# One block of a two-block model: a recurrence solved on blocks of 64 tokens, and another order of transfers and sums in its keyed experts

### What is the reference?

```python
def frame_step(state, inp):
    r_t, w_t, k_t, v_t, kk_t, a_t = inp
    sa = jnp.einsum('bhij,bhj->bhi', state, -kk_t)
    state = (state * w_t[:, :, None, :] + sa[..., None] * (kk_t * a_t)[:, :, None, :]
             + v_t[..., None] * k_t[:, :, None, :])
    return state, jnp.einsum('bhij,bhj->bhi', state, r_t)
```

```python
q = (xb @ w_q).reshape(t, PEER_HEADS, 2, PEER_HALF)
s = jnp.einsum('thpd,hpkd->thpk', q, sub_keys)
# top 16 of each side, top 16 of their pairs: idx, best_s
gate = jax.nn.softmax(best_s, axis=-1)
h = jax.nn.gelu(jnp.einsum('thkd,td->thk', u_table[idx], xb), approximate=False)
return jnp.einsum('thk,thkd->td', gate * h, v_table[idx])
```

### What was edited?

In the recurrence every 128 x 128 matrix is kept as two 64 x 64 blocks stacked on the partitions (`A`, `U`, `N`, `Ti`, `Y` and the masks are half as wide). A 128 x 128 x 128 matmul becomes two of 64 x 64 x 64, one per chunk c, issued alternately; VectorE's reads have half the columns. Heads are grouped by parity. In a level the U products come ahead of the Ti products. The products of a pair of heads are read by fewer, wider VectorE instructions. The share of the outputs that comes from the states is issued earlier, and outputs use one PSUM bank for each chunk. GpSimd builds each mask whole and copies its two diagonal blocks.

In the keyed experts: query tables lie contiguous in HBM; the first ten u rows are loaded to places of their own during the queries; all rows of the gates' start are four earlier (FIRST_QUAD 53) and 10 instead of 6 dots precede them; sparse gates are finished by row 118; dots end in row 119 and the first 18 v sums are put behind u rows 122 to 127; `add_x` stands ahead of the v rows, and a gather from number 28 on may use the four slots in `xT`.

```diff
             def level_y(it, l):
                 for g in range(2):
                     pe.wait_ge(inv, it * INV + 2 * l + g + 1)
-                    for h in group(g):
-                        last = nc.tensor.matmul(m.ps[:, Y_AT + g, (h % H2) * P:(h % H2 + 1) * P], N[:, h, :],
-                                                U[:, it % 2, h, :], start=True, stop=True)
+                    for f in range(F):
+                        for c in range(2):
+                            last = nc.tensor.matmul(m.ps[chunk(c), Y_AT + g, cols(f)], N[chunk(c), g * F + f, :],
+                                                    U[chunk(c), it % 2, g * F + f, :], start=True, stop=True)
                     last.then_inc(y_done, 1)
...
+                for k in range(2):
+                    f = 2 * fp + k
+                    for x, src in enumerate((w.b, w.k)):
+                        for c in range(2):
+                            for par in range(2):
+                                rows = rows_of(par)
+                                out = m.ps[chunk(c), P1_AT + 2 * fp + par, :].rearrange("p (y k x t) -> p y k x t", y=2, k=2, x=2)
+                                last = nc.tensor.matmul(out[:, :, k, x, :], src[rows, f, chunk_tokens(it, c)],
+                                                        KR[rows, it % 2, f, c, :, :], start=True, stop=True)
...
-FIRST_QUAD = 57
+FIRST_QUAD = 53
+AHEAD_ROWS = (4, 8, 12, 16, 20, 24, 28, 48, 52, 56)
+RING_FIRST = 28
...
-    dst, src = columns(m.i["peer_w_q"], 2 * HEADS)(m.raw[:, n % RAW, :], n % (2 * HEADS), 0)
-    sp.dma_start(dst, src).then_inc(m.q_full[n % RAW], 16)
+    sp.dma_start(m.raw[:, n % RAW, :], m.i["peer_w_q"][n % (2 * HEADS)]).then_inc(m.q_full[n % RAW], 16)
...
-    early = 4 * [3] + first + choice + 2 * (4 * [3] + choice) + [6]
-    rows = [2 + r % 2 if r > FIRST_QUAD else 0 for r in range(KEYS)]
+    early = 4 * [3] + first + choice + 2 * (4 * [3] + choice) + [10]
+    rows = [0 if r <= FIRST_QUAD else 2 + r % 2 if r <= FIRST_QUAD + QUADS else 3 for r in range(KEYS)]
...
                 table.load_queries(sp, n)
-            for k in range(2 * KEYS):
+                if n - RAW < len(table.ahead):
+                    table.load_ahead(sp, n - RAW)
+            for k in range(len(table.ahead), 2 * KEYS):
                 table.load(sp, k)
...
             pe.wait_ge(lowered, QUADS)
+            add_x()
             for r in range(KEYS):
                 product(r)
-                if r == 2:
-                    add_x()
...
                 dots(ROW_DOTS[r] - ROW_DOTS[r] // 2)
-            dots(DOTS)
-            for n in range(len(DENSE), TT):
-                softmax(n)
+                if r in SPARSE_GATE_ROWS:
+                    softmax(len(DENSE) + SPARSE_GATE_ROWS.index(r))
+                if dots_by(r - 3) == DOTS:
+                    sums(ROW_SUMS)
...
-EXP_ROWS = (30, 47, 125, 126)
+EXP_ROWS = (26, 43, 100, 101)
+SPARSE_GATE_ROWS = (117, 118)
+ROW_SUMS = 3
-TURN_ROWS = (48, 54)
+TURN_ROWS = (44, 50)
```

More of the change, by code:

```diff
@@ L1652, in allocate_masks @@
     masks = Shared()
-    masks.part = sb("mask_part", [P, 4, P])
-    masks.low = sb("mask_low", [P, P])
-    masks.pair, masks.pairT = sb("mask_pair", [P, P]), sb("mask_pairT", [P, P])
-    masks.lev = sb("mask_lev", [P, LEVELS, P])
+    masks.whole = sb("mask_whole", [P, P])
+    masks.part = sb("mask_part", [P, 2, CHUNK])
+    masks.low, masks.same = sb("mask_low", [P, CHUNK]), sb("mask_same", [P, CHUNK])
+    masks.pair, masks.pairT = sb("mask_pair", [P, CHUNK]), sb("mask_pairT", [P, CHUNK])
+    masks.lev = sb("mask_lev", [P, LEVELS, CHUNK])
     return masks
@@ L1984, in masked_values @@
                 for h in range(HEADS):
-                    last = nc.tensor.matmul(m.ps[:, MV_AT, h * DH:(h + 1) * DH], by_keys(it, h, 1),
-                                            Vt[:, it % 2, h * DH:(h + 1) * DH], start=True, stop=True)
+                    for c in range(2):
+                        last = nc.tensor.matmul(m.ps[chunk(c), MV_AT, head_cols(h)], A[chunk(c), 0, place(h), 1, :],
+                                                Vt[chunk(c), it % 2, head_cols(h)], start=True, stop=True)
                 last.then_inc(mv, 1)
@@ new lines, in outputs @@
+            def outputs(it):
+                pe.wait_ge(yo_begun, it + 1)
+                for f in range(F):
+                    for x, src in enumerate((SA, Vt)):
+                        for c in range(2):
+                            for par in range(2):
+                                h = 2 * f + par
+                                left = SA[chunk(c), h, :] if x == 0 else Vt[chunk(c), it % 2, head_cols(h)]
+                                last = nc.tensor.matmul(m.ps[rows_of(par), YO_AT + c, cols(f)], left,
+                                                        A[chunk(c), 1 + it % 2, place(h), x, :], start=False, stop=x == 1,
+                                                        skip_group_check=True)
@@ L2038, in _ @@
                     state_w(it - 1, 0)
[L2039 to L2040 removed]
+                if new:
+                    products(it, 0)
                 if old:
                     state_sa(it - 1, 0)
[L2043 to L2044 removed]
+                if new:
+                    products(it, 1)
+                    lower_products(it)
                 if old:
@@ L2060, in _ @@
                     level_tu(it, 1)
+                    level_y(it, 2)
+                if old:
+                    outputs_from_states(it - 1)
+                if new:
+                    level_tu(it, 2)
+                    level_y(it, 3)
                 if old:
                     outputs(it - 1)
-                for l in range(2, LEVELS if new else 2):
-                    level_y(it, l)
+                for l in range(3, LEVELS if new else 3):
+                    if l >= 4:
+                        level_y(it, l)
                     level_tu(it, l)
@@ L2132, in read_products @@
-                nc.vector.tensor_tensor(N[:, h, :], m.ps[:, P2_AT + h % 2, 0:P], low[:], ALU.mult).then_inc(p_read, 1)
+                for par in range(2):
+                    a = par * F + 2 * fp
+                    nc.vector.tensor_tensor(A[:, both, a:a + 2, :, :].rearrange("p y k x t -> p y (k x) t"),
+                                            m.ps[:, P1_AT + 2 * fp + par, :].rearrange("p (y a t) -> p y a t", y=2, t=CHUNK),
+                                            part[:].unsqueeze(2).to_broadcast([P, 2, 4, CHUNK]), ALU.mult).then_inc(p_read, 1)
@@ L2197, in _ @@
                     state_w(it - 1, 0)
-                for h in range(HEADS if new else 0):
-                    read_products(it, h)
+                if new:
+                    read_products(it, 0)
+                    read_products(it, 1)
+                    read_lower(it)
                 if old:
```

313 lines of the change are left out of this document (173 added, 140 removed).

### What did one profiled run look like?

One profiled execution on the slowest core, in us unless ns is written; L12 is line 12 of the kernel. 1 busy time (PEld: TensorE's weight loads), 2 busy tenths in 40 slices (PEclk: granted clock), 3 DMA queues, 4 the chain that ended last, 5 costly groups with the idle time before them and its releaser, 6 DMA issues. The chain is left out here.

```text
span 2827.6 us, 32278 instructions
## 1 busy us (share of the span) xinstructions
PE 2508.5 (89%) x11766; PEld 1876.8 (66%) x11766; DVE 1905.2 (67%) x3343; ACT 1044.7 (37%) x1886; POOL 673.2 (24%) x626
## 2 busy tenths in 40 slices
PE   3999839999986999867888988999999999999990
PEld 2875637888874866547886767888888874444440
DVE  5649447888874215675553648999589976666669
ACT  3238436877763236530002231111677740000000
POOL 0000011211200000200000003344466665444444
PEclk8999959999997989988898999999999999999995
DMA  7841146687662331220001238999899999999997
GB/s 271 276 174 73 52 188 247 267 322 297 266 251 79 93 82 45 64 67 12 1 1 68 67 90 260 318 333 331 308 409 409 406 387 410 409 409 409 409 409 299
DMA packets 271516, 655.21 MB, mean 232 GB/s; under 512 B 25472, under 2 KB 140416, under 8 KB 255872
## 3 DMA queue, kind: packets, MB, share of 16 engines
q1 hardware_dynamic: 189280, 376.28, 36.7%
q0 software_dynamic: 82080, 276.88, 25.5%
HBM read 662.50 MB, written 34.60 MB: 247 GB/s over the span
## 5 line engine op out<-in xcount | busy, mean ns | idle before, releaser
L2574 POOL DMA_INDIRECT sp_rows<-in_u_rows,sp_flat x184 | 221.5, 1204 | 726.5 <-DVE sp_flat L3009 524.0
L285 DVE TENSOR_TENSOR wide_low<-wide_raw,wide_high 128x2048 fp32r<-128x2048 f32 x138 | 312.5, 2291 | 63.5 <-ACT wide_high L278 61.5
L2742 PE MATMUL ps<-xT,raw 128*128 128x256 f32 x1536 | 342.5, 379 | 0.3 <-DMA raw<-in_u 0.3
L2772 PE MATMUL ps<-raw,tb_made 128*128 128x512 f32 x768 | 335.1, 592 | 0.8 <-DMA raw<-in_v 0.8
L2742 PEld LDWEIGHTS ps<-xT,raw 128*128 128x128 f32 x1536 | 287.9, 190 | 37.7 <-DMA raw<-in_u 0.7
L171 DVE TENSOR_TENSOR w_low<-raw,w_high 128x1024 fp32r<-128x1024 f32 x90 | 110.0, 1224 | 248.2 <-ACT w_high L162 247.8
L278 ACT CAST wide_high<-wide_raw 128x2048 fp32r<-128x2048 f32 x138 | 261.6, 1915 | 22.0 <-PE ps L335 15.9
L2772 PEld LDWEIGHTS ps<-raw,tb_made 128*128 128x128 f32 x768 | 145.8, 190 | 184.4 <-issue 182.7
L2583 DVE SCALAR_TENSOR_TENSOR sp_rows<-sp_rows,sp_x 128x1024 f32<-128x1024 f32 x184 | 223.0, 1221 | 22.6 <-DMA sp_rows<-in_u_rows,sp_flat 18.3
L2592 DVE SCALAR_TENSOR_TENSOR sp_x<-sp_rows,sp_coef,sp_x 128x1024 f32<-128x1024 f32 x118 | 150.6, 1287 | 72.3 <-DMA sp_rows<-in_v,sp_flat 71.8
L2909 ACT ACTIVATE pe_root<-pe_root 128x1 f32<-128x1 f32 x4 | 0.8, 203 | 501.5 <-issue 477.5
(11 more groups left out here) (516 smaller groups left out, 5400.6 us busy)
## 6 DMA issues: line engine op xcount, KB each, us to landing
wide_raw<-in_w_experts SPq DMA_DIRECT2D x96, 1024.0 KB
raw<-in_u SPq DMA_DIRECT2D x96, 512.0 KB
raw<-in_v SPq DMA_DIRECT2D x96, 512.0 KB
ada_raw<-in_ada_w SPq DMA_DIRECT2D x24, 1024.0 KB, 7.7
raw<-in_w_in SPq DMA_DIRECT2D x42, 512.0 KB, 3.8
raw<-in_peer_w_q SPq DMA_DIRECT2D x32, 512.0 KB
tb_ring<-in_u SPq DMA_DIRECT2D x32, 512.0 KB
tb_ring<-in_v SPq DMA_DIRECT2D x32, 512.0 KB
```

The costliest lines, as they stand in the source:

```text
L285: self.m.nc.vector.tensor_tensor(self.low_of[:, n % self.READY, :], self.raw[:, n % self.RAW, :], self.high_of[:, n % self.READY, :].bitca ...
L2574: self.m.nc.gpsimd.indirect_dma_start(out=self.rows(g), out_offset=None, in_=src, in_offset=bass.IndirectOffsetOnAxis(ap=self.flat[:, tile ...
L2742: last = nc.tensor.matmul(m.ps[:, HID + r % 2, 0:DT], u[:, c, :], m.xT[:, c, 0:DT], start=c == 0, stop=c == KT - 1)
L2772: last = nc.tensor.matmul(m.ps[:, Y + 2 * n + half, :], made[:, r, n * P:(n + 1) * P], v[:, half * T:(half + 1) * T], start=r == 0, stop=r ...
```

### What were the times without the change?

| | us |
|---|---|
| median of 3 runs (lowest, highest) | 2830.22 (2829.77, 2835.93) |
| profiled execution, its own time | 2829.56 |
| its span, first to last instruction | 2827.6 |
| PE busy | 2508.5 |
| DVE busy | 1905.2 |
| ACT busy | 1044.7 |
| POOL busy | 673.2 |

### What was predicted before the run?

Recurrence bound by no full engine; keyed experts by TensorE's last product plus VectorE's tail, or the gathers. Recurrence gains 96 less 40 for the clock, keyed experts 18: 2829.56 - 56 - 18 = 2755.6, so 2756 us; range 2705 to 2828.

### Faster or slower?

Change in run time: -4.9%.

The changed kernel takes 2694.44 us (median of 4 runs, 2691.04 to 2696.70) where the kernel before took 2833.07 in the same comparison (2829.77 to 2838.67): ratio 0.9508, 95% interval 0.9486 to 0.9529. The gain is 139 us; I had forecast 2756, a gain of 74, with a range that ended at 2705. So the direction was right and the size was wrong.

A forecast was written before the change was run, and what follows sets the result against it.

The forecast's parts named there:

- The clock term: Recurrence: TensorE's 1.2 GHz level would cost 40 us, a third of its 123 us busy time; bounds 0 to about 100.
- The woven part: Recurrence, a new part with an old part woven in: 60.0 us becomes 37, three times.
- The new work: Recurrence, a first part without old work: 49.7 us becomes 27.4, through shorter levels, products and start of the inverses.
- the old work: Woven parts: `state_w` and outputs pair up, about 4 us saved; 3 given back for the chain of states.
- Rival C: Recurrence levels: two chunks writing one PSUM bank don't run together; 58 of 96 us stay, total 2810; chance 0.17.
- D: Recurrence: chunks don't run together and 1.2 GHz holds for more; 2864 at one half; chance 0.17.
- Rival B: Full clock holds all through the recurrence: 2716 us; chance 0.12.
- Transfers 15.6 + 3.6: Keyed experts: earlier gates close a thin transfer stretch, 15.6 us; early sums and `add_x` fill a second, 3.6 us.
- the table term: Keyed experts: whole-row query tables remove 5.9 us of TensorE waiting; its end moves some 5 us earlier.
- Gates 14 us earlier: Keyed experts: VectorE reaches the start of the gates at 1983.5 instead of 1997.
- up to 4 us of TensorE waiting that costs nothing: Keyed experts, at the earlier gates: TensorE may wait up to 4 us, free because the queries give it.
- The tail of 59 us: End of keyed experts, from VectorE's first norm to the span's end: 59.1 us that does not shrink.

The follow-up runs named there:

- before_filler_all: Kernel before plus unused 128 x 128 x 128 matmuls: eighteen in each part's wait for the inverses, three in each of six last-part waits; 0.9938, recurrence 241.1 us.
- filler_all: Changed kernel plus unused 128 x 128 x 128 matmuls: twelve ahead of each part's first level, three in each of six last-part waits; 0.9472, recurrence 126.3 us.
- outputs_at_once: Changed kernel with both shares of the outputs put back together where all outputs stood before; 0.9506 to the kernel before, woven part 31.4 us.
- products_in_turn: Changed kernel with the products issued tile by tile instead of in rotation over four tiles; 0.9552 to the kernel before, recurrence 148.5 us.
- probe: Changed kernel plus twelve rows of 32 unused small matmuls in different tile and bank patterns, for durations only; rows 2 and 3 (diagonal tiles, one or two banks): 0.058 us each.
- levels_in_turn: Changed kernel with a level's matmuls in runs of four per chunk instead of alternating; 0.9548 to the kernel before, recurrence 148.9 us.

### Why was the prediction wrong, by its own steps?

**The clock term failed, 40 us.** I charged "a third, 40 us" of TensorE's busy time on top of durations from the kernel before. Two errors in it. These durations already held that kernel's own low clock, 15 us by before_filler_all, so only a difference could be charged; and the difference is -5, since the changed kernel pays 10 (filler_all). What I read out of rows 5, that narrow tiles stay at 1.2 GHz once there, was wrong as a cause: with the waits filled the same tiles run at 0.99, and without fillers the first part goes from 0.50 back to 1.00 on narrow tiles alone. In the changed kernel each low stretch inside the recurrence begins behind a wait for the inverses or in the last part. Some 4 of the 5 us are the last part's: 26 us, 18 with fillers before; 18 and 14 now. The rest lies behind the waits for the inverses, which became shorter (3.6 and 3.2 instead of 4.5 and 4.7 us). The bounds, 0 to 100, had no room for a gain.

**The woven part, 37 forecast, 30.6 measured: 19 us in three.** The new work was right: 26.7 us for a first part of 27.4, a level 3.07 for 3.2, the start of the inverses 1.80 for 1.8 (VectorE, 1284.94 to 1286.74). That the products fit is partly luck: TensorE makes them in 2.6 us, not 4.5, as they rotate over four tiles, but VectorE's reads end only 4.45 us behind their start. The step that failed is the old work: "about 4" saved and "I give back 3". Woven less first part was 10.3 us and is 3.9; nothing was given back. Most of it is the outputs. TensorE's rows at their start and at the first row behind them, before and after (in the changed kernel they stand in two places):

```profile
1360.75 0.43 PE L2025 MATMUL ps<-rc_A,cols 128*64 128x128 f32 x2
...
1367.03 2.05 PE L1965 MATMUL ps<-rc_U,rc_N 128*128 128x128 f32 x16
```

```profile
1324.70 1.13 PE L2067 MATMUL ps<-rc_KR,rc_S 64*64 64x64 f32 x32
1325.64 0.66 PE L2009 MATMUL ps<-rc_Y,rc_Ti 64*64 64x64 f32 x16
...
1328.33 0.28 PE L2079 MATMUL ps<-rc_A,cols 64*64 64x64 f32 x2
...
1329.37 0.66 PE L2009 MATMUL ps<-rc_Y,rc_Ti 64*64 64x64 f32 x16
```

They held TensorE for 6.3 us and hold it for 2.0 (0.94 + 1.04): 4.3 of the 6.4 us, more than the 4 that I gave to them and `state_w` together. No run separates what the tiles and what the zero corners, now left out, give of it. outputs_at_once puts at most 0.8 down to the place; the rotation of the products lengthens first and woven parts alike (products_in_turn), so it is not in the 6.4. The other 2 us a part are not isolated. The last part, 21 against 18, is the same step: its outputs took 10.6 us at the lower clock (1521.61 to 1532.2) and take 4.1 (1409.72 to 1413.8).

**Rival C and D fell.** The levels pair up in one bank: 0.058 us, and rows 2 and 3 of the probe are equal to 0.01 us. The rule of the Trainium skill that the prediction quoted (TensorEngine Tiling (Array Packing), Restrictions and Gotchas) speaks of row tiles in one bank without regard to partitions; here the two tiles write different partitions of it, and this trace shows no cost. By that rule the time would have been C's 2810. Rival B (2716) was the nearest case: it charged nothing for the clock and had the same too long woven part.

**Keyed experts, 18 forecast, 16.4 in the profiles: right in size, wrong in the split.** "Transfers 15.6 + 3.6" from the gates' start and the early sums are 5.6 together. Query tables and the ten rows ahead, for which I counted 5.9 us of TensorE's end and nothing for the transfers, are 12.7. The first u row comes some 10 us earlier with them (129.7 instead of 140.2), and the tables make nearly all of that: 130.8 without the rows ahead, 139.1 with the old tables. By this the table term was too small: the tables start the whole stream of rows earlier, and the transfers were the later of the two ends (406 GB/s through the v rows). How the 12.7 divide between the tables and the ten rows ahead, which I cost at nothing, no run separates. "Gates 14 us earlier" came out as 12.6 on VectorE (the placement at 322.3 instead of 334.9 us behind the keys) and 17.4 on TensorE (first gate at 323.1 instead of 340.5), and "up to 4 us of TensorE waiting that costs nothing" was 6.9 us that made TensorE the equal bound. The tail of 59 us did not move, as forecast: 59.05 in both.

**Sum.** Forecast 2756, profile 2691: 40 from the clock, 19 from the woven parts, 4 from first and last part, 1 from the keyed experts and the stages between, the rest rounding. The 5 us that the clock gave lie inside the parts.

### What carries over to other kernels?

Split small matmuls into blocks of the array and issue neighbours to different tiles: 0.116, 0.058 and 0.030 us for 64 x 64 x 64 in float32 on one, two and four tiles; the order of independent matmuls alone was worth 12 us here. When durations come from a trace, the clock is already in them: charge only what the change adds to or takes from the waits ahead of low stretches, and with both signs. Where two chains end together (last product, last sum), taking back one edit shows only what the other chain leaves free; take them back together too.

### What did the hardware show that I had not expected?

Two tiles with the same rows, the same columns, or neither cost the same, 0.058 us a matmul, the diagonal pair also in one bank. Runs of four in a tile lose only a third (0.077): by the starts in levels_in_turn TensorE begins the next run in the free tile while one to two matmuls of the run before it have not started. Idle TensorE time can be bought back: twelve useless matmuls in the wait of 3.2 to 3.6 us of each of four parts made the stage 6 us shorter, and none of them delayed the level behind (the wait left is 0.34 to 0.73 us).
